# The attention units of a two-layer trunk: first scores inside the projection, difference chain in four pieces, no clock keepers between pairs

## What was changed

The scores of the first pair are issued inside the last projection chunk, between its two token tiles; ScalarE takes the first unit's exponentials before it evicts that chunk and the last FoX rows. The two keeper matmuls in each pair are removed (those after the units stay). The difference of two Diff heads is cut into four parts, one after each unit of pairs 8 to 11, and its squares and their sum are taken once for all four heads after the last pair's negations.

```diff
@@ -476,11 +476,13 @@
                         ins = pe.transpose(bank(to, P, at=c * SEQ + t * P), src[:, t, k * P:(k + 1) * P], ident)
                 ins.then_inc(xt_ps, 1)
 
-            def token_major(b, L, s):
+            def token_major(b, L, s, middle=None):
 
                 n = CHUNK
                 wv = [a[:, 0:DC * n].rearrange("p (k n) -> p k n", k=DC) for a in parts(L, s)]
                 for t in range(T):
+                    if t and middle is not None:
+                        middle()
                     for k in range(DC):
                         if t == 0 and k % (DC // 2) == 0:
                             half(L, s, 2 * k // DC)
@@ -536,12 +538,27 @@
                     for b in range(4):
                         turn(b, h, b)
                     keep_clock(12, 4)
+                def unit_scores(p):
+
+                    if p >= 2:
+                        pe.wait_ge(neg_ok, UNITS * L + 2 * p - 2)
+                    two = [(u, rows_of(u)) for u in (2 * p, 2 * p + 1)]
+                    for u, (q, k, _) in two:
+                        pe.matmul(bank(u % 4, P), q[:, 0:P], k[:, 0:P], start=True, stop=True)
+                    for u, (q, k, _) in two:
+                        pe.matmul(bank(u % 4, SEQ, at=P), q[:, P:SEQ], k, start=True, stop=True).then_inc(s_ps, 1)
+
+                def first_scores():
+
+                    pe.wait_ge(tb_act, 12 * L + 10)
+                    unit_scores(0)
+
                 def chunk(i):
 
                     if i == I_KCV:
                         ins = first_chunk(chunk_bank(i), L, IN_SLOT[i], 4 * L, last_turn if L else None)
                     elif i != I_REM:
-                        ins = token_major(chunk_bank(i), L, IN_SLOT[i])
+                        ins = token_major(chunk_bank(i), L, IN_SLOT[i], first_scores if i == I_FV else None)
                     else:
                         half(L, IN_SLOT[i], 0)
                         half(L, IN_SLOT[i], 1)
@@ -655,16 +672,6 @@
                 for t in range(T):
                     fox_rows(1, t, 2 + t)
 
-                def unit_scores(p):
-
-                    if p >= 2:
-                        pe.wait_ge(neg_ok, UNITS * L + 2 * p - 2)
-                    two = [(u, rows_of(u)) for u in (2 * p, 2 * p + 1)]
-                    for u, (q, k, _) in two:
-                        pe.matmul(bank(u % 4, P), q[:, 0:P], k[:, 0:P], start=True, stop=True)
-                    for u, (q, k, _) in two:
-                        pe.matmul(bank(u % 4, SEQ, at=P), q[:, P:SEQ], k, start=True, stop=True).then_inc(s_ps, 1)
-
                 def unit_turn(u):
 
                     pe.wait_ge(p_ok, UNITS * L + u + 1)
@@ -696,16 +703,13 @@
 
                 pe.wait_ge(tb_act, 12 * L + 12)
                 pe.wait_ge(pj_act, 5 * (L + 1))
-                for p in range(UNITS // 2):
+                for p in range(1, UNITS // 2):
                     unit_scores(p)
+                    unit_turn(2 * p - 2)
                     if p > 1:
-                        keep_clock(2, 4 + (2 * p - 2) % 2)
-                    if p:
-                        unit_turn(2 * p - 2)
-                        if p > 1:
-                            unit_values(2 * p - 3)
-                        unit_turn(2 * p - 1)
-                        unit_values(2 * p - 2)
+                        unit_values(2 * p - 3)
+                    unit_turn(2 * p - 1)
+                    unit_values(2 * p - 2)
                 unit_turn(UNITS - 2)
                 unit_values(UNITS - 3)
                 unit_turn(UNITS - 1)
@@ -1054,10 +1058,11 @@
                     fox_turned(8 + t, 0, t, t)
                 roots(I_FK)
                 high(L, S_OUT)
-                plain(I_FV)
-                for t in range(T):
-                    fox_turned(10 + t, 1, t, 2 + t)
                 for u in range(UNITS):
+                    if u == 1:
+                        plain(I_FV)
+                        for t in range(T):
+                            fox_turned(10 + t, 1, t, 2 + t)
                     act.wait_ge(neg_ok, UNITS * L + u + 1)
                     Pu = Pb[:, u % 4, :]
                     act.activation(Pu[:, 0:P], Pu[:, 0:P], ACT.Exp, bias=nmax[:, u, 0:1], scale=-1.0,
@@ -1468,26 +1473,26 @@
                     dve.tensor_tensor(cf[:, :, k, j:j + 4], gate[:, :, k, j:j + 4], rden[:, us, :].rearrange("p u t -> p t u"),
                                       ALU.mult).then_inc(cf_ok, 1)
 
-                def differences(g):
-
-                    us = reciprocals(g)
+                def difference(g, part):
+
+                    us = slice(4 * g, 4 * g + 4)
                     rr = rden[:, us, :].rearrange("p (h c) t -> p h c t", c=2)
-                    step(dve.tensor_scalar(rr[:, :, 1, :], rr[:, :, 1, :], lam[:, L:L + 1], None, ALU.mult))
-                    settle()
                     j = 2 * (g - U_DIFF // 4)
                     dm = heads(mix[:, :, 768 + j * HD:896 + j * HD])
                     od = O[:, us, :, :].rearrange("p (h c) t d -> p h c t d", c=2)
                     tm = ar(A_TMP, T, 2, HD)
-                    dve.wait_ge(o_ok, G_FOX * L + g + 1)
-                    for c, o in ((0, dm), (1, tm)):
-                        step(dve.tensor_tensor(o, od[:, :, c, :, :].rearrange("p h t d -> p t h d"),
+                    if part == 0:
+                        reciprocals(g)
+                        step(dve.tensor_scalar(rr[:, :, 1, :], rr[:, :, 1, :], lam[:, L:L + 1], None, ALU.mult))
+                    elif part < 3:
+                        dve.wait_ge(o_ok, G_FOX * L + g + 1)
+                        settle()
+                        c = part - 1
+                        step(dve.tensor_tensor((dm, tm)[c], od[:, :, c, :, :].rearrange("p h t d -> p t h d"),
                                                last(rr[:, :, c, :].rearrange("p h t -> p t h"), HD), ALU.mult))
-                    settle()
-                    step(dve.tensor_tensor(dm, dm, tm, ALU.add))
-                    settle()
-                    step(dve.tensor_tensor(tm, dm, dm, ALU.mult))
-                    settle()
-                    step(dve.tensor_reduce(dst[:, 0, :, j:j + 2], tm, AX, ALU.add))
+                    else:
+                        settle()
+                        step(dve.tensor_tensor(dm, dm, tm, ALU.add))
 
                 def negate(u):
 
@@ -1515,10 +1520,16 @@
                         negate(2 * p + k)
                         if p:
                             turned_out(2 * p - 2 + k)
+                        if 8 <= p < 12:
+                            difference(2 + (p - 8) // 2, p % 2 * 2 + k)
                     if p in (2, 4, 10, 12):
                         nsa_factors(p // 2 - 1)
-                    elif p in (8, 11):
-                        differences((p - 4) // 2)
+                settle()
+                dm = heads(mix[:, :, 768:D])
+                tm = ar(A_TMP, T, 4, HD)
+                step(dve.tensor_tensor(tm, dm, dm, ALU.mult))
+                settle()
+                step(dve.tensor_reduce(dst[:, 0, :, :], tm, AX, ALU.add))
                 settle()
                 dve.tensor_scalar(dst[:, 0, :, :], dst[:, 0, :, :], 1.0 / HD, EPS, ALU.mult, ALU.add).then_inc(dms_ok, 1)
                 for k in range(2):
```

## What the kernel has to compute

```python
# FoX, NSA (selected, window), Diff: all of this form
sc = einsum('bqhd,bkhd->bhqk', q, k) * scale
pr = masked_softmax(sc, kpos <= qpos)
o  = einsum('bhqk,bkhd->bqhd', pr, v)
# Diff: two maps a head, then a norm over the head's 64 columns
a   = pr[:, :, 0] - lam * pr[:, :, 1]
out = rmsnorm(einsum('bhqk,bkhd->bqhd', a, v), subln_w) * (1 - lambda_init)
# then: mix = concat(fox, nsa, diff);  h = h + mix @ w_out
```

## Where the time went without the edit

| | before |
|---|---|
| median of 3 runs | 2157.45 us (2156.95 to 2162.39) |
| profiled execution's own time | 2157.94 us |
| its span | 2156.2 us |
| TensorE matmul busy | 2075.4 us, 96% of the span |
| VectorE busy | 1639.1 us, 76% |
| ScalarE busy | 954.3 us, 44% |
| TensorE's part of the chain that ended last | 86% |

### One profiled run, no edit

How to read it: one execution, slowest core, us unless ns; L and a number is a source line. 1 busy time by engine, 2 the same in 40 slices (tenths; PEclk the granted TensorE clock), 3 DMA queues, 4 the chain that set the end, 5 groups by cost and what they waited for, 6 DMA issues and landing times.

```text
span 2156.2 us, 44566 instructions
## 1 busy us (share of the span) xinstructions
PE 2075.4 (96%) x16954; PEld 1894.2 (88%) x16974; DVE 1639.1 (76%) x2759; ACT 954.3 (44%) x1423; POOL 854.1 (40%) x360
## 2 busy tenths in 40 slices
PE   6989988999999999999989899899999999999998
PEld 6979988888999898999888799898798989989997
DVE  4563798998998999667354628989989989987773
ACT  5564443334444444434555544343344444444344
POOL 4534640003444444444555267200044344443444
PEclk9999999999999999999999999899999999999999
DMA  6403442444555445555444044334455544544553
GB/s 239 153 26 138 159 155 100 157 164 168 183 179 181 176 175 177 185 183 195 156 159 155 1 157 157 137 116 159 156 176 175 177 179 179 185 175 177 193 186 107
DMA packets 48521, 342.59 MB, mean 159 GB/s; under 512 B 5536, under 2 KB 6560, under 8 KB 7200
## 3 DMA queue, kind: packets, MB, share of 16 engines
q1 hardware_dynamic: 47984, 337.94, 43.9%
q10 hardware_dynamic: 432, 3.21, 0.4%
HBM read 340.08 MB, written 1.05 MB: 158 GB/s over the span
## 4 chain that ended last, share of the span: by engine, by line
PE 86%; DVE 5%; ACT 3%; issue 2%; POOL 2%; DMA 1%; SPq 0%; DVEq 0%; ACTq 0%; POOLq 0%
PE psum L455 26%; PE psum L456 25%; PE psum L457 25%; PE psum L774 2%; PE psum L783 1%; POOL wl L375 1%; ACT wh L363 1%; DMA ring<-stream 1%; DVE wl L375 1%; PE psum L674 1%; PE psum L598 1%; PE psum L744 1%; PE psum L469 1%; PE psum L666 1%; DVE arena L1661 1%
## 5 line engine op out<-in xcount | busy, mean ns | idle before, releaser
L375 POOL TENSOR_TENSOR wl<-ring,wh 128x1024 fp32r<-128x1024 f32 x336 | 829.3, 2489 | 1241.9 <-ACT wh L363 1238.6
L363 ACT ACTIVATE wh<-ring 128x1024 fp32r<-128x1024 f32 x628 | 627.9, 1047 | 378.2 <-PE psum L457 365.3
L455 PE MATMUL psum<-xh,wh 128*128 128x256 f32 (+1 forms) x2320 | 668.9, 288 | 13.1 <-DVE wl L375 12.2
L456 PE MATMUL psum<-xl,wh 128*128 128x256 f32 (+1 forms) x2320 | 660.3, 285 | 0.0
L457 PE MATMUL psum<-xh,wl 128*128 128x256 f32 (+1 forms) x2320 | 660.3, 285 | 0.0
L455 PEld LDWEIGHTS psum<-xh,wh 128*128 128x128 f32 (+1 forms) x2320 | 447.8, 193 | 15.5 <-issue 13.8
L456 PEld LDWEIGHTS psum<-xl,wh 128*128 128x128 f32 (+1 forms) x2320 | 448.1, 193 | 1.3
L457 PEld LDWEIGHTS psum<-xh,wl 128*128 128x128 f32 (+1 forms) x2320 | 447.5, 193 | 0.2
L455 PE MATMUL psum<-wh,Wh 128*128 128x512 f32 (+1 forms) x1056 | 412.9, 391 | 4.3 <-POOL Wl L1231 2.0
L456 PE MATMUL psum<-wl,Wh 128*128 128x512 f32 (+1 forms) x1056 | 408.8, 387 | 0.0
L457 PE MATMUL psum<-wh,Wl 128*128 128x512 f32 (+1 forms) x1056 | 407.7, 386 | 0.0
(11 more groups left out here) (236 smaller groups left out, 2062.0 us busy)
## 6 DMA issues: line engine op xcount, KB each, us to landing
ring<-stream SPq DMA_DIRECT2D x318, 1024.0 KB, 4.8
arena<-keys ACTq DMA_DIRECT2D x2, 1024.0 KB, 6.6
smr<-rows SPq DMA_DIRECT2D x1, 1090.0 KB, 11.0
smr<-rows ACTq DMA_DIRECT2D x1, 1090.0 KB, 5.4
h<-x SPq DMA_DIRECT2D x1, 1024.0 KB, 5.0
out<-h SPq DMA_DIRECT2D x4, 256.0 KB, 2.1
sm<-cols SPq DMA_DIRECT2D x1, 728.0 KB, 9.1
kst<-consts SPq DMA_DIRECT2D x1, 495.5 KB, 7.7
```

What stands on the lines that cost most here:

```text
L363: nc.scalar.activation(wh[:, buffer_of(L, n), c], ring[:, (L * SLOTS + n) % RING, c], ACT.Copy).then_inc(hi_ok, 1)
L375: eng.tensor_tensor(wl[:, b, c], ring[:, (L * SLOTS + n) % RING, c], wh[:, b, c].bitcast(F32), ALU.subtract).then_inc(done, 1)
L455: pe.matmul(o, a[0], b[0], start=start, stop=False, **kw)
L456: pe.matmul(o, a[0], b[1], start=False, stop=False, **kw)
```

## Expected

It took TensorE to bound the pairs until the differences, then VectorE, with a 1.2 GHz tail. Gains of 1.9, 3.2, 4.6 and 5.8 us made 15.5; with a slightly smaller second layer and a deduction, 26 in all: 2131 us, range 2122 to 2160.

## Timing with the edit

| | before | after |
|---|---|---|
| median of 4 runs | 2157.2 us (2153.0 to 2162.39) | 2134.51 us (2130.08 to 2136.08) |
| profiled execution's own time | 2157.94 us | 2136.08 us |
| its span | 2156.2 us | 2134.3 us |
| TensorE matmul busy | 2075.4 us, 96% | 2063.9 us, 97% |

What follows compares the result with a forecast made beforehand.

Steps and rivals of the forecast that it cites:

- Without the long waits the tail runs at 2.4 GHz, 5.8 us less a layer: Tail, 16.30 us mostly at 1.2 GHz: no long wait ahead, so 2.4 GHz and about 10.5 us, squares included.
- In pairs 8 to 12 VectorE becomes the bound, 4.6 us less: Five pairs taking 20.80 us: VectorE's 17.5 us loses some 2.6 and bounds them with small gaps, about 16.2 us.
- Six pairs without keepers gain their 0.54 us each, 3.2 us: Six pairs before the differences, 3.30 us each and bound by TensorE: without keepers 2.75 us a pair.
- The early scores gain 1.9 us at the start: Start, 6.30 us with TensorE busy 3.86: first pair's scores and exponentials done earlier, 1.9 us less.
- A part taken off for clock lost somewhere: Both layers: an unsized deduction for lost clock, leaving 26 us in all.
- The rival: without keepers the clock falls early in the pairs, 2193 us: Ten pairs at 1.2 GHz, some 20 us more a layer, tail still slow; chance 0.16 of slower by over 0.3%.
- a fall at the differences alone would about cancel the gain: Milder case of the rival: the clock falls only at the differences, leaving about no gain; no chance of its own.

## Review

### Why the prediction was right, and where its terms were off

The forecast was 2131 us (2122 to 2160), the measured time 2134.5: 26 us forecast, 22.7 measured. The main cause of the measured gain is that the difference of the Diff heads no longer stands in one piece on VectorE between two pairs, where TensorE waited for it and then ran at a lower clock. Undoing this part alone (the squares moved back with it) brought the kernel back to 2154.97 us, 0.9995 of the time before; undoing the keepers' removal alone, to 2142.19. With the difference whole and TensorE's idle time behind it filled with constants the kernel took 2142.34 us. So of the 20.5 us of the pieces 12.6 are clock and 7.8 waiting by the medians; by the stretches in the traces it is about half each.

- *Without the long waits the tail runs at 2.4 GHz, 5.8 us less a layer.* Half right. The waits of 2.4 us at pair 11, which were followed by tails at a granted clock of 0.58 and 0.80, are gone. But the forecast put the squares into the tail as VectorE work and missed that they delay a copy for which TensorE waits: TensorE now waits 1.5 us there, after which the clock stayed at 1.00 in the first layer (11.6 us of tail, 4.7 less) and fell in the second (0.87 over the stretch, 12.9 us, 1.2 less, from a tail of before that had itself been shorter, 14.1 us). With the keepers put back, and with the first scores put back, it fell behind this wait in both layers, so the first layer's full clock was luck in part. This is the largest error of the sum: 5.8 us for both layers where 11.6 were forecast.
- *In pairs 8 to 12 VectorE becomes the bound, 4.6 us less.* Right in sign, wrong in the limit. The forecast took 2.6 us of squares and sums off VectorE's 17.5 and, with gaps, came to 16.2 us for the five pairs. VectorE is busy 13.6 us there, as its additions also no longer take the 1.3 us that they took beside GpSimd's work, and TensorE becomes the bound, busy 15.27 of 15.30 us. The gain was 5.5 and 6.1 us.
- *Six pairs without keepers gain their 0.54 us each, 3.2 us.* Mis-sized: 2.0 us. A pair went from 3.30 to 2.96 us on the mean. The first three transposes behind the scores took 0.33 us with keepers ahead of them and 0.48 without.
- *The early scores gain 1.9 us at the start.* Mis-sized: 0.7 us, in both layers. The stretch from the second pair's scores on did shrink, from 4.76 us with both pairs' scores in it to 3.00. But the first pair's scores now take 0.85 us inside the projection, which ends about 1 us later, and the second pair still waits 1.02 us for the last evictions of FoX. The forecast also took the first transpose to come at 116.08 us; that is the second unit's, and the first unit's came at 115.21.
- *A part taken off for clock lost somewhere* (from about 31 us for both layers to 26). The terms were 10.5 us too high in the tails, the start and the six pairs, and 2.4 too low in the five pairs; this round sum, not a row, took off 5 of the 8 us between. That the total came near is luck to that extent.
- *The rival: without keepers the clock falls early in the pairs, 2193 us.* It didn't happen here: 1.00 in all pairs of both layers. It is real, though, as long as the waits stand: in the kernel before with the keepers taken out the second layer ran its pairs 10 to 12 at 0.52, and that run gained nothing (2155.55 us, ratio 1.0001). The forecast also said that a fall at the differences alone would about cancel the gain, and with the difference whole and no keepers it did (2154.97 us).

So beside the waits the keepers about paid for themselves, and the three parts don't add: taking the keepers out alone gives nothing, and with the difference in pieces it gives 7.7 us.

The run with constants in the idle time also bears on what moves the clock. The Trainium skill, "TensorE: Matmul & The Clock Gate", Part 1, says that "the default state is throttled, and activity releases the throttle"; the traces agree in part. Matmuls on constants in the idle time, with nothing of VectorE's work changed, kept the granted clock at 1.00 through pairs 8 to 12, where without them it fell in one layer to 0.50. Against the sentence stands the kernel before with the keepers taken out: there TensorE was busy 16.60 of 16.60 us and the clock was 0.52, so activity alone did not raise it, and the measurement decides. The same page of the Trainium skill, under "HAM oscillation — how this bites in real kernels", puts such losses in a matmul kernel down to waits for DMA of about 3 to 5 us between bursts of matmuls; here shorter waits, for VectorE, were followed by the same, with 0.58 in both tails behind waits of 2.8 us.

### What to carry to other kernels

In this kernel a block of work on a helper engine between two steps of a pipeline cost TensorE twice: the wait, and the low clock on what stood behind it, about half each of 20.5 us. Cut such work into pieces that fit the helper's slack in each step, and then try whether clock keepers still pay; alone, their removal showed nothing here. Where the work can't be cut, matmuls on constants placed inside the wait gave back 12.6 us, while the ones beside steps that TensorE itself bounded cost 7.7. When work is moved out of one wait, look for the copy or semaphore that stands behind it in its new place.

### What the runs showed of the hardware

- The same wait doesn't always cost the clock. Of ten waits of about 1.5 us of TensorE in the units (behind pair 8's whole difference without keepers, and in the tail with the difference in pieces), seven were followed by a granted clock of 0.50. In one execution the wait behind pair 8's difference brought the clock down in one layer and left it at 1.00 in the other. All five waits of 2.4 to 2.8 us at pair 11 were followed by a tail at 0.58 to 0.80. Waits of about 1 us at the start did it once, in the kernel before with the keepers taken out, and not in the two layers of the kernel before. A single profile of such a stretch is one draw: the four runs of the changed kernel spread over 6 us.
- Once down, the clock could stay down although TensorE was never idle: 16.60 us busy of 16.60 at 0.52, in the kernel before without keepers. In the changed kernel's second tail it was back after less than 4 us (0.50 from 1214.8 to 1218.2 us). What decides this was not tried.
- Three transposes of 128 x 128 took 0.48 us directly behind scores that use 64 or 32 of the rows, and 0.33 us behind full-height matmuls. In the last two pairs, whose scores use 66 rows, they took 0.33 to 0.34 us directly behind them. Why was not tried.
- VectorE's additions and products of 128 x 256 took 0.42 us alone and 1.29 to 1.38 us while GpSimd worked on products of 128 x 512, in both layers of the kernel before. No run moved GpSimd's work, so the two are shown together and not as cause and effect.
